# Three split buffers instead of four, a larger early part of expert 1, its down weights in four transfers, and extra idle products in the router

### What does this kernel compute?

```python
def reference(x, ...):
    for l in range(DEPTH):                       # DEPTH = 1
        mix = hybrid_mixer(h, w_in[l], ..., w_bm[l], w_bf[l], w_o[l])
        h = layer_norm(DN_ALPHA * h + mix, ln1_g[l], ln1_b[l])
        ffn = moe_ffn(h, w_router[l], b_router[l], w_gu[l], b_gu[l], w_dn[l], b_dn[l])
        h = layer_norm(DN_ALPHA * h + ffn, ln2_g[l], ln2_b[l])

def hybrid_mixer(h, ...):
    proj = h @ w_in + b_in                       # 1024 -> 5648 columns
    ...
    y = sigmoid(gm) * (hm @ w_bm) + sigmoid(gf) * (hf @ w_bf)
    return y @ w_o

def moe_ffn(h, ...):
    logits = xt @ w_router + b_router
    top_v, top_e = lax.top_k(logits, TOP_K)      # 4 of 32 experts
    gate = softmax(top_v)
    ...
    def expert_block(tok_b, e):
        gu = xb @ w_gu[e] + b_gu[e]              # 1024 -> 2048
        x_glu = minimum(x_glu, 7); x_lin = clip(x_lin, -7, 7)
        act = x_glu * sigmoid(1.702 * x_glu) * (x_lin + 1)
        return act @ w_dn[e] + b_dn[e]           # 1024 -> 1024
```

### What does the change do?

- `SPLITS` goes from 4 to 3: three split buffers. The last SPLITS units of the output projection are the ones that TensorE works off token half by token half, so these are now three.
- The fourth buffer's place is free, so three quarters of piece (1, 1) are loaded early (3 MB in place of 2 MB), and its rest is 1 MB in place of 2 MB.
- Expert 1's down piece is loaded in four transfers of 1 MB. Each waits until the matching quarter of expert 0's first piece has been used by expert 0's last item; before, one transfer of 4 MB waited for all of it.
- TensorE gets idle products (128x128 bf16, their result is not used): 14 after the router's logits of token half 0, 8 before those of half 1 (after the bias product), 5 after the turn of the tokens, 8 after the turn of the gates.

```diff
-SPLITS = 4
+SPLITS = 3
...
+        chunk_used = sem("chunk_used"); dn_first = sem("dn_first")
...
-            load_part(1, 1, MID, PIECE_WORDS, gu_early[1])
+            load_part(1, 1, MID // 2, PIECE_WORDS, gu_early[1])
...
-            load_part(1, 1, 0, MID, piece_in[1])
+            load_part(1, 1, 0, MID // 2, piece_in[1])
...
-            wait_free(1, DN)
-            load_part(1, DN, 0, PIECE_WORDS, piece_in[DN])
+            first_last = sp.value_load(last_item[0:1, 0:1], min_val=0, max_val=MAX_ITEMS - 1)
+            sp.wait_ge(piece_in[DN], 16)
+            for c in range(PIECE_C):
+                if c < PIECE_C - 1:
+                    sp.wait_ge(chunk_used, first_last * (PIECE_C - 1) + (c + 1))
+                else:
+                    sp.wait_ge(released, first_last * PIECES_E + 1)
+                load_part(1, DN, c * 2 * D_FF, (c + 1) * 2 * D_FF, dn_first if c < PIECE_C - 1 else piece_in[DN])
...
                 for c in range(KC):
                     if c % 4 == 0:
+                        if tt == 1 and c == 0:
+                            keep_busy(8, 4)
                         pe.wait_ge(hT_a, 2 * tt + c // 4 + 1)
...
                 last.then_inc(lg_ps, 1)
+                if tt == 0:
+                    keep_busy(14, 4)
...
             turn_tokens(1)
+            keep_busy(5, 0)
             pe.wait_ge(bias3_in, 12 * 16)
...
             turn_gates()
+            keep_busy(8, 0)
             pe.wait_ge(tables, 1)
...
                         if part == PIECE_C - 1:
                             last.then_inc(released, 1)
+                        elif by_chunk and k == 0:
+                            last.then_inc(chunk_used, 1)
...
                     pe.wait_ge(piece_in[GU_PIECES], e * 16 + 16)
+                    if dn_parts:
+                        pe.wait_ge(dn_first, 16 * (PIECE_C - 1))
...
-            expert(0, 0, 0, end)
+            expert(0, 0, 0, end, by_chunk=True)
             add_residual()
             for step in range(1, RING):
-                end = expert(step, step, end)
+                end = expert(step, step, end, dn_parts=step == 1)
```

More of the change, by code:

```diff
@@ L957, in _, with expert @@
             item_tables()
-            def expert(e, step, begin=None, end=None, tail_parts=1):
+            def expert(e, step, begin=None, end=None, tail_parts=1, by_chunk=False, dn_parts=False):
                 if begin is None:
```

### What does the profiler show before the change?

One profiled execution on the slowest core, in us unless ns is written; L12 is line 12 of the kernel. 1 busy time (PEld: TensorE's weight loads), 2 busy tenths in 40 slices (PEclk: granted clock), 3 DMA queues, 4 the chain that ended last, 5 costly groups with the idle time before them and its releaser, 6 DMA issues.

```text
span 1138.6 us, 20157 instructions
## 1 busy us (share of the span) xinstructions
PE 965.8 (85%) x8085; PEld 503.2 (44%) x8086; DVE 403.6 (35%) x995; ACT 273.0 (24%) x427; POOL 19.1 (2%) x50
## 2 busy tenths in 40 slices
PE   8999999997689979666969969696996999969974
PEld 7898999632225524121414314141442444423431
DVE  7977777732113323111313313121331333212324
ACT  6645364311112212111202202121221221111211
POOL 4000000100000000000000000000000000000000
PEclk9999999899789989878989979898998999989987
DMA  9764277999998999999999999999999999999996
GB/s 355 271 243 148 76 295 286 381 387 428 435 428 351 424 437 428 433 432 428 436 426 437 427 436 429 434 432 429 435 426 439 426 436 429 433 433 428 436 418 254
DMA packets 22114, 442.48 MB, mean 389 GB/s; under 512 B 2752, under 2 KB 4288, under 8 KB 6592
## 3 DMA queue, kind: packets, MB, share of 16 engines
q1 hardware_dynamic: 21936, 441.72, 91.7%
q10 hardware_dynamic: 144, 0.26, 0.1%
HBM read 440.34 MB, written 1.05 MB: 388 GB/s over the span
## 4 chain that ended last, share of the span: by engine, by line
DMA 68%; PE 28%; DVE 2%; ACT 1%; issue 1%; SPq 1%; DVEq 0%
DMA ring<-in_w_gu 43%; DMA ring<-in_w_dn 24%; PE bank L979 6%; PE bank L633 4%; PE bank L634 4%; PE bank L635 4%; PE bank L1017 4%; DMA ring<-in_w_in 1%; PE bank L896 1%; PE bank L881 1%; ACT split L1057 0%; PE bank L856 0%; PE bank L706 0%; PE bank L837 0%; PE bank L683 0%
## 5 line engine op out<-in xcount | busy, mean ns | idle before, releaser
L979 PE MATMUL bank<-ring,arena 128*32 128x512 f32 x3136 | 410.2, 661 | 123.6 <-DMA ring<-in_w_gu 123.5
L979 PEld LDWEIGHTS bank<-ring,arena 128*32 128x32 f32 x3136 | 140.1, 120 | 360.8 <-issue 188.9
L1017 PE MATMUL bank<-ring,arena 128*32 128x512 f32 x1568 | 184.0, 599 | 30.3 <-DMA ring<-in_w_dn 30.2
L1622 DVE TENSOR_SCALAR arena<-bank 128x256 f32<-128x256 f32 x49 | 20.8, 425 | 438.1 <-PE bank L979 438.1
L1223 ACT ACTIVATE arena<-arena 128x256 f32<-128x256 f32 x49 | 20.5, 418 | 455.9 <-DVE arena L1622 455.9
L1017 PEld LDWEIGHTS bank<-ring,arena 128*32 128x32 f32 x1568 | 67.0, 110 | 110.5 <-issue 84.4
L633 PE MATMUL bank<-split 128*128 128x256 f32 (+1 forms) x352 | 109.1, 310 | 4.3 <-DVE ring L1363 1.6
L634 PE MATMUL bank<-split 128*128 128x256 f32 (+1 forms) x352 | 107.1, 304 | 0.0
L635 PE MATMUL bank<-split 128*128 128x256 f32 (+1 forms) x352 | 107.0, 304 | 0.0
L1229 ACT ACTIVATE arena_split<-bank,arena 128x512 fp32r<-128x512 f32 x49 | 33.7, 687 | 205.1 <-PE bank L1017 205.1
L1057 ACT CAST split<-ring 128x1024 fp32r<-128x1024 f32 x57 | 59.5, 1046 | 70.2 <-PE bank L635 66.1
(11 more groups left out here) (283 smaller groups left out, 756.1 us busy)
## 6 DMA issues: line engine op xcount, KB each, us to landing
ring<-in_w_gu SPq DMA_DIRECT2D x61, 4096.0 KB, 28.9
ring<-in_w_dn SPq DMA_DIRECT2D x30, 4096.0 KB, 21.9
ring<-in_w_in SPq DMA_DIRECT2D x10, 2048.0 KB, 10.7
ring<-in_w_gu SPq DMA_DIRECT2D x4, 2048.0 KB, 10.2
ring<-in_w_branch SPq DMA_DIRECT2D x2, 2048.0 KB, 8.3
ring<-in_w_dn SPq DMA_DIRECT2D x2, 2048.0 KB, 9.3
ring<-in_w_gu SPq DMA_DIRECT2D x4, 1024.0 KB, 24.9
ring<-in_w_dn SPq DMA_DIRECT2D x4, 1024.0 KB, 25.2
```

The costliest lines, as they stand in the source:

```text
L979: last = pe.matmul(bank[0][SLOTS * q:SLOTS * (q + 1), :], xgT[:, c % 2, c // 2, :], piece(PIECES_E * step + k)[:, o:o + 512], start=(c == ...
L1017: last = pe.matmul(bank[2][r:r + SLOTS, :], actT[:, f % 2, SLOTS * (f // 2):SLOTS * (f // 2 + 1)], piece(PIECES_E * step + GU_PIECES)[:, f ...
```

### How fast was the old version?

| | before |
|---|---|
| time, median of 3 runs | 1137.73 us (1137.37 to 1140.04) |
| profiled execution: its time / its span | 1140.47 us / 1138.6 us |
| PE busy | 965.8 us (85%) |
| DVE busy / ACT busy | 403.6 us (35%) / 273.0 us (24%) |
| q1 (weights), share of 16 DMA engines | 441.72 MB, 91.7% |
| chain that ended last | DMA 68%, PE 28%, DVE 2% |

### What was predicted before the run?

Weight loads were taken to bound the kernel from about 230 us. The terms 3.8 - 1.3 + 0.4 - 0.7 = 2.2 us gained led to 1135.5 us, range 1131.8 to 1139.3 us.

### Faster or slower?

About level: a run takes 0.31% less time than it did.

The changed kernel takes 1135.13 us (median of 10 runs, 1134.47 to 1136.74), the kernel before 1137.62 us beside it (10 runs, 1136.91 to 1140.04). The ratio is 0.9969, with an interval of 0.996 to 0.9978: 0.3% faster, 2.5 us by the medians. The ratio is estimated from all runs of both kernels, so it can differ a little from that of the medians. The profiled execution took 1135.03 us with a span of 1133.3 us.

The account below looks back on a forecast made before the run.

Parts of the forecast that it names:

- idle products: On the chain between the router's logits and the first item: a cost counted as 1.3 us.
- three buffers: Late in the mixer, 150 to 200 us: one split buffer less stalls TensorE on late splits, costing 0.7 us.
- early 1 MB: DMA queue after the mixer: 1 MB loaded early empties it sooner, which by itself earns nearly nothing.
- early issue: Expert 1's down piece: its first of four transfers can go near 225.7 us, 3.8 us earlier than 229.56 us.
- a better clock: Expert 0's first item: idle products may raise its clock, giving back about 0.4 us of its first quarter.
- the loads bound the kernel: From about 230 us on: weight loads bound the kernel and carry the 2.2 us gained to the end.
- The way to slower: Attention steps: VectorE falls behind, TensorE stalls some 8 us with three buffers, to 1143 us; chance of slower 0.12.

### Why was the prediction right in its sum and wrong in its terms?

The prediction gave 1135.5 us, range 1131.8 to 1139.3 us, and the kernel takes 1135.13 us. That the sum came out is in good part luck: of the terms that it added, one was far too large, one was missing, and one had the wrong sign. The idea behind it held: after the mixer the weight loads set the time for most of the run, and what is won where they start again is carried to the end.

The main cause of the gain is a pair of edits: 1 MB less of expert 1's weights stands in the DMA queue after the mixer, and the next load is allowed as soon as a quarter of expert 0's first piece has been used. Together, without the idle products, they gave a ratio of 0.9979 (interval 0.997 to 0.9987; medians 1137.60 and 1135.73 us). With the four transfers alone the kernel stayed within noise (0.9991, 0.9981 to 1.0001), as it did with three buffers and the early 1 MB alone (0.9997, 0.9987 to 1.0008). With the pair kept but the 1 MB put back behind the mixer the time rose again, from 1135.73 to 1137.44 us, 1.5 us by the means (0.8 to 2.2 us).

How the parts act together is seen in when the load behind the mixer, expert 1's down piece, is issued, and in when the last down piece of the kernel is issued. Both are counted here in us ahead of an execution of the kernel before near its median (226.89 and 1091.47 us), one trace each:

| kernel | first issue, ahead by | last issue, ahead by |
|---|---|---|
| before, the execution with half clock | -2.67 | -3.01 |
| idle products alone | -0.61 | -0.62 |
| three buffers and the early 1 MB alone | 0.40 | 0.03 |
| the whole change | 2.05 | 1.90 |
| the pair, without idle products | 3.20 | 3.11 |
| four transfers alone | 2.17 | -0.13 |
| the pair, 1 MB put back behind the mixer | 2.37 | 1.20 |

In the first five the queue was dry or nearly so at that issue, and the lead of the issue is carried to the end within 0.4 us. Fewer bytes ahead of a queue that runs dry anyway are worth nothing by themselves: with three buffers alone it was dry from 225 to 227 us (share 0.00) and the next load came at 226.49 us, 0.40 us earlier than before. In the last two the queue was still full (share 0.99 and 1.04 from 225 to 226 us), and the early issue is not carried. With both parts the queue runs down just when the early issue comes. One measured size agrees: the pair has 1 MB less to move than the kernel with the 1 MB behind the mixer, which is 2.4 us at the 430 GB/s that the kernel before moves from 250 to 300 us, and it moves less from 222 to 232 us, 351 against 384 GB/s, which is 0.33 MB or 0.8 us; the difference is 1.6 us.

Two things stay open. The same sum does not fit each part alone: the four transfers moved 0.64 MB more than the kernel before from 222 to 232 us (383 against 319 GB/s), worth 1.5 us, and its mixer ended only 0.42 us later; yet a load on which the later chain of that execution hangs landed at 328.08 us, before at 328.00 us. And the gain of the pair over the sum of its parts is within the noise of the times. The trace of the pair, too, is of its fastest execution, 1133.80 us against a median of 1135.73 us, so a lead of 3.11 us is more than the kernel shows as a rule.

Step by step:

- The early issue was put at 3.8 us of gain. Alone it measured 1.0 us, and not clear of noise. Two things were missed. First, the reading took the issue at 229.56 us as the typical one. In that execution the granted clock was 0.50 from 218 to 221 us and from 225 to 227 us; another one, near the median, has 1.00 there and issues at 226.89 us, so that 2.7 us of the distance was the run and not the kernel. The hint was in the times: the profiled execution took 1140.47 us, 2.7 us over the median of 1137.73 us. Second, at that issue the queue had only just run dry: the DMA share was 0.73 from 225 to 226 us in the run near the median.
- The early 1 MB was said to earn nearly nothing by itself. By itself that is what it measured (0.9997), but the prediction carried this zero into the sum of the whole change. Beside the four transfers the same 1 MB was worth 1.5 to 1.7 us. This is the term that was missing, and it made up for most of the one that was too large.
- Three buffers were to stall TensorE for 0.7 us, read from the stretch of 150 to 200 us. TensorE was busy for all of 150 to 200 us with either number; VectorE's busy 39.42 us of 50 did not mean that it was late. Three buffers did bring a wait for a split, but in the first 20 us: 1.12 us at 19.02 us. It was outweighed, since ScalarE no longer waits for a later unit's weights before it copies the second block out (at 15.06 us, before at 18.32 us), which ended two waits of TensorE of 1.6 us together. The mixer's two closing loads went out at 208.49 to 209.12 us in the four traces with three buffers and at 209.58 to 210.08 us in the four with four. With three buffers alone 0.40 us of that reached the first item.
- The idle products were counted with 1.3 us on the chain. Their records are 0.78 and 0.45 us there, 1.23 us. The size came out, but not from the row that was named for it: 0.84 us for ten, partly at half clock, makes 1.85 us for 22. The net delay of the first item at full clock was 0.7 us. The 0.4 us that a better clock was to give back on the first quarter was not seen as such: their net effect alone was none (1.0, 0.9991 to 1.0009). Whether they pay in the whole change is open: the ratio is 0.9969 with them and 0.9979 without, and the intervals overlap.
- That the loads bound the kernel from about 230 us on, and carry the difference to the end, held with one exception. In the profiled execution before, TensorE stands on the chain from 331 to 390 us, and the DMA share falls to 0.56 and 0.41 in the two stretches of 5 us from 345 to 355 us; every other trace has such a hole between 340 and 355 us. The lead passes it through TensorE: the stretch ends at 390 us in this execution, at 387 us in the one near the median and at 384 us in the kernel with the pair. Between the near-median execution before and the changed kernel the distance at expert 31's down piece is 1.9 us (1091.47 and 1089.57 us), and the end of the kernel adds less than 0.3 us (the output stores start at 1129.91 and 1127.73 us).
- The way to slower that was named, an 8 us stall by three buffers, did not happen.

The two stretches of the hole in the profiled execution before (busy us of each engine, then PEclk, DMA share, GB/s):

```profile
345.00:350.00 5.00, 5.00 (x52) 2.64 (x48) 1.76 (x5) 1.55 (x3) 0.00 (x0) 1.00 0.56 242
350.00:355.00 5.00, 5.00 (x54) 2.62 (x48) 0.43 (x3) 0.65 (x1) 0.00 (x0) 1.00 0.41 111
```

On the clock, the Trainium skill (TensorE: Matmul & The Clock Gate, "What's actually happening") says that the granted clock has two levels and that the number of products at the low one, counted from a kernel's start, varies from run to run of the same kernel. The traces agree on the two levels, and show such a variation in the middle of a kernel: two executions of one kernel show 0.50 and 1.00 in the same stretch, and the first item's 56 products take 7.91 and 6.21 us.

On cutting a 4 MB load into four, the Trainium skill (DMA: Bandwidth & Descriptors, "Bandwidth") advises transfers of at least 1 MiB. No loss of rate by the cut is seen here: from 232 to 242 us, behind the restart, the engines moved 451 GB/s with the four transfers alone and 438 GB/s in the kernel before.

### What carries over to other kernels?

Where transfers bound a kernel, count for every stretch both the bytes that are still to be moved and the time at which the queue runs dry. In these runs an earlier permission to load was carried to the end only where the queue had run down, and fewer bytes only where the next load was ready; edits of the two kinds are to be judged together. Before durations are read from one trace, compare the profiled execution's own time with the median: here it was 2.7 us above before the change, and 1.9 us below in the trace of the pair, each about as much as the whole change brought.

### What did the runs show of the hardware that was not expected?

The granted clock in a router made of short operations differs between executions of one kernel: 0.50 or 1.00 for the 3 us from 218 to 221 us. With the first item's products, of which some ran at 0.50 as well, this moves the release of its piece by 2.5 us. With one split buffer less the end of the mixer came earlier, since the order of ScalarE's program at the start mattered more (a 2.84 us wait for a load) than the wait for a split that came with it (1.12 us).
